# The 3 MB copy of the bias table: issued at the end of the modulation quarters instead of at the seam ahead of the first feed-forward

## What was changed

The wait and the DMA of the table's copy are taken from the seam and stand behind the loop over the quarters, ahead of the copy to `xv`.

```
@@ -858,6 +858,8 @@
                     for b in range(2):
                         act.wait_ge(S("xk_turned"), b + 1)
                         f(xkT[:, 2 * b:2 * b + 2, :].rearrange("p h n -> p (h n)"), PB[6 + b][:, :], ACT.Copy, "xk_out")
+            act.wait_ge(S("rel_row"), 2)
+            act.dma_start(rel_d, relrow[:, :].unsqueeze(1).broadcast_to([NH, P, REL_W])).then_inc(S("rel_out"), 16)
             act.wait_ge(slab_used, 17)
             for r in range(RB):
                 act.activation(xv[:, r, :], PB[6 + r][:, :], ACT.Copy, scale=mem_scale(r)).then_inc(chunk_out, 1)
@@ -1052,8 +1054,6 @@
             last_squared("o", "wout", st.lin - 1)
             post_root("o")
             chunk_left("o")
-            act.wait_ge(S("rel_row"), 2)
-            act.dma_start(rel_d, relrow[:, :].unsqueeze(1).broadcast_to([NH, P, REL_W])).then_inc(S("rel_out"), 16)
 
             def ffn(k, pre, after, more, gain=None):
```

## What the kernel has to compute

```
def first_block(...):
        ada = jax.nn.silu(c) @ w_ada[l] + b_ada[l]
        shift_m, scale_m, gate_m, shift_f, scale_f, gate_f = [...]
        h = rms_norm(x, g_pre_mix[l]) * (1.0 + scale_m) + shift_m
        z = h @ w_in[l]
        ...                                    # attention and gated linear attention
        x = x + gate_m * rms_norm(o, g_post_mix[l])
        h = rms_norm(x, g_pre_ffn[l]) * (1.0 + scale_f) + shift_f
        f = (jax.nn.silu(h @ w_ffn_gate[l]) * (h @ w_ffn_up[l])) @ w_ffn_down[l]
        x = x + gate_f * rms_norm(f, g_post_ffn[l])

def nsa_attention(...):                        # second block
    def head_bias(dist):
        return tab_g[:, :, rel_bucket(dist)]   # a bias for each of 16 heads and each distance
    ...
        s_w = einsum('bqghd,bkgd->bghqk', qg, kw) * scale + head_bias(d_w)
```

## Baseline

| | |
|---|---|
| median of 3 runs | 2633.98 us (2633.96 to 2635.87) |
| the profiled execution | 2634.19 us, of which the span of the trace is 2632.3 us |
| PE, DVE, ACT busy | 2554.6, 2034.6, 1294.5 us |
| the table's copy | issued by ACT at 488.57 us, 35.1 us to landing, 3.15 MB |
| SP's wait for it | at about 1290 us |

### One profiled run, no edit

How to read it: one execution, slowest core, us unless ns; L and a number is a source line. 1 busy time by engine, 2 the same in 40 slices (tenths; PEclk the granted TensorE clock), 3 DMA queues, 4 the chain that set the end, 5 groups by cost and what they waited for, 6 DMA issues and landing times.

```text
span 2632.3 us, 32128 instructions
## 1 busy us (share of the span) xinstructions
PE 2554.6 (97%) x12009; PEld 2111.7 (80%) x12009; DVE 2034.6 (77%) x2093; ACT 1294.5 (49%) x1458; POOL 0.2 (0%) x4
## 2 busy tenths in 40 slices
PE   5999999899999999999999999999999999999999
PEld 4778778788887888887998888887888888888887
DVE  6868788888888888887446666565688888888886
ACT  5344464454444445444445545444654555545554
POOL 0000000000000000000000000000000000000000
PEclk8999999999999999999999999999999999999999
DMA  9979879977776556654854444555456666566664
GB/s 343 365 275 319 322 272 347 235 277 255 254 252 210 194 191 194 201 195 140 243 170 150 146 151 156 170 198 176 160 168 199 192 197 199 192 192 198 199 193 144
DMA packets 268685, 568.22 MB, mean 216 GB/s; under 512 B 10401, under 2 KB 47135, under 8 KB 259248
## 3 DMA queue, kind: packets, MB, share of 16 engines
q1 hardware_dynamic: 266530, 563.83, 63.9%
q10 hardware_dynamic: 2064, 3.15, 1.0%
HBM read 561.69 MB, written 5.24 MB: 215 GB/s over the span
## 4 chain that ended last, share of the span: by engine, by line
PE 81%; DVE 6%; ACT 2%; issue 2%; DMA 1%; DVEq 0%; ACTq 0%
PE bank L1488 15%; PE bank L1490 15%; PE bank L1489 15%; PE bank L1894 9%; PE bank L1896 9%; PE bank L1895 9%; DVE wl L2305 3%; DVE TB L2305 1%; ACT wh L721 1%; DMA raw<-in_w_ffn_up 1%; PE bank L1443 1%; PE bank L2125 1%; PE bank L1862 1%; ACT wh L1123 1%; PE bank L2073 1%
## 5 line engine op out<-in xcount | busy, mean ns | idle before, releaser
L2305 DVE TENSOR_TENSOR wl<-raw,wh 128x2048 fp32r<-128x2048 f32 (+4 forms) x506 | 982.6, 1948 | 393.3 <-ACT wh L721 373.8
L721 ACT ACTIVATE wh<-raw 128x2048 fp32r<-128x2048 f32 (+4 forms) x362 | 678.8, 1875 | 949.3 <-PE bank L1490 685.6
L1488 PE MATMUL bank<-wh,XTh 128*128 128x512 f32 (+4 forms) x1368 | 530.9, 388 | 12.3 <-DVE wl L2305 8.6
L1490 PE MATMUL bank<-wh,XTl 128*128 128x512 f32 (+4 forms) x1368 | 520.8, 381 | 0.0
L1489 PE MATMUL bank<-wl,XTh 128*128 128x512 f32 (+4 forms) x1368 | 519.8, 380 | 0.0
L1894 PE MATMUL bank<-wh,XTh 128*128 128x512 f32 x920 | 363.9, 396 | 5.1 <-DVE wl L2305 4.0
L1896 PE MATMUL bank<-wh,XTl 128*128 128x512 f32 x920 | 358.7, 390 | 0.0
L1895 PE MATMUL bank<-wl,XTh 128*128 128x512 f32 x920 | 358.5, 390 | 0.0
L1488 PEld LDWEIGHTS bank<-wh,XTh 128*128 128x128 f32 x1368 | 258.8, 189 | 62.5 <-DVE wl L2305 10.3
L1490 PEld LDWEIGHTS bank<-wh,XTl 128*128 128x128 f32 x1368 | 258.2, 189 | 43.3
L1489 PEld LDWEIGHTS bank<-wl,XTh 128*128 128x128 f32 x1368 | 258.8, 189 | 40.6 <-issue 0.5
(11 more groups left out here) (364 smaller groups left out, 2917.9 us busy)
## 6 DMA issues: line engine op xcount, KB each, us to landing
raw<-in_w_ada SPq DMA_DIRECT2D x64, 1024.0 KB, 5.2
raw<-in_w_in SPq DMA_DIRECT2D x48, 1024.0 KB, 5.2
raw<-in_w_ffn_gate SPq DMA_DIRECT2D x44, 1024.0 KB, 5.1
raw<-in_w_ffn_up SPq DMA_DIRECT2D x44, 1024.0 KB, 5.2
raw<-in_w_ffn_down SPq DMA_DIRECT2D x44, 1024.0 KB, 5.0
raw<-in_w_gate SPq DMA_DIRECT2D x44, 1024.0 KB, 5.2
raw<-in_w_up SPq DMA_DIRECT2D x44, 1024.0 KB, 5.1
raw<-in_w_down SPq DMA_DIRECT2D x44, 1024.0 KB, 5.1
```

Source lines behind the costliest of these rows:

```text
L721: act.activation(wh[:, st.lin % 2, 0:width], raw[:, st.raw % 4, 0:width], ACT.Copy).then_inc(hi_made, 1)
L1488: pe.matmul(out_, hi_t[:, k, rows], w[0][:, q, :], start=first and q == 0, stop=False)
L1490: mm = pe.matmul(out_, lo_t[:, k, rows], w[0][:, q, :], start=False, stop=last and q == n - 1)
L2305: return dve.tensor_tensor(out_, a, b, op)
```

## A guess before measuring

PE was taken to set the pace, with loads close behind where the copy goes. 25.0 us of idle, 1.6 of clock, 0 for issue and seam make 26.6 us: 2660.6 us, chance 0.80, range 2653 to 2666.

## On the chip

Run time went up by 0.73%.

The changed kernel takes 2654.63 us (median of four runs, 2651.04 to 2657.37) beside 2634.78 us for the kernel before: 1.0073 times as long, with a 95% interval of 1.0061 to 1.0085, which is 16 to 22 us. The forecast was 26.6 us more. The profiled execution is the slowest of the four: its span is 2655.0 us, 22.7 over the span of before.

What follows compares the result with a forecast made beforehand.

Steps and rivals of the forecast that it cites:

- two rivals: Queues taking turns, 2656 us, chance 0.07; part of the stall being made up, 2654 us, chance 0.06.
- the forecast's own 2658 to 2663: 2658: issue waits for the slab copy's end, no clock loss; 2663: clock loss of 3.8 us.
- The issue: End of the quarters: ACT's issue at 176.87 to 177.5, under its last slab copy, costs 0 us.
- Taking the copy from the seam: Ahead of the first feed-forward: no load was late there, so freeing the DMA engines gains 0 us.
- a load issued after the copy stands behind all of it: End of the quarters: S0 and n2 wait for the whole copy, though on another queue; n2 lands at 216.2.
- the term of 25.0 us of idle more than before: Ahead of n2's gate products: PE starts at 219.9 instead of 194.92, idle 25.0 us more.
- the prediction's own sign, weight packets beside the copy's between 182 and 209: Weight packets beside the copy's in that stretch would show the forecast wrong: turns or bandwidth only.
- queues take turns: Engines alternate between copy and loads packet by packet; some 22 us of stall in several pieces, 2656 us; chance 0.07.
- The clock: Behind PE's long idle at n2: restart at the lower clock loses 1.6 us, with 0 and 3.8 as ends.
- part of the stall is made up: From 200 to 480 us, PE's 6.8 us of idle absorbs stall; 19.8 us stay, 2654 us; chance 0.06.
- 25.0 + 1.6 + 0: PE's added idle at n2, clock loss and ACT's issue; with 0 for the seam, 26.6 us in all.

Runs made afterwards that it cites:

- the feed-forward run: Whole copy moved from the seam into the first feed-forward, behind ACT's last slab copy of the first chunk; 2646.46 us, 12 us more than the kernel before.
- The run on SP's queue: Whole copy at the changed kernel's place, but issued by SP ahead of the bias row instead of by ACT; 2666.51 us, 30.5 us more than the kernel before.
- the half by columns: Against the changed kernel: only the first 192 of 384 numbers of every row copied at the end of the quarters, the rest at the seam; 2649.21 us.
- its repeat: The changed kernel measured and profiled once more, nothing altered; 2656.42 us, 1.0063 to 1.0097 times the kernel before.
- half: Against the changed kernel: only 64 of 128 rows per head copied at the end of the quarters, the other half at the seam; 2649.06 us.
- three quarters: Against the changed kernel: only 96 of 128 rows per head copied at the end of the quarters, the last quarter at the seam; 2651.16 us.
- one slab later: Against the changed kernel: whole copy still on ACT's queue, but issued behind ACT's copy of n0; 2652.77 us, 18.6 more than the kernel before.

## Afterwards

### Why the prediction came out as it did

**Where it was right.** The sign, the place and the chain: n2's load is late, ACT's copy, DVE's low half, aT and the gate products follow, and PE loses the time for good. The time of 2654.63 lies in the range of 2653 to 2666, near its low end, which stood there for two rivals and not for the forecast's own 2658 to 2663; that it lies inside is in part luck. The issue cost ACT nothing, though it started 0.7 us ahead of the last slab copy and not just behind its start. Taking the copy from the seam gained nothing: 22.0 us of shift ahead of the seam and 22.0 behind it, and the feed-forward run says the same.

**The step that failed** is "a load issued after the copy stands behind all of it", and with it the term of 25.0 us of idle more than before, which measured 17.6 and 17.7 (PE's idle of 18.02 and 18.11 us less the 0.43 of before). By the prediction's own sign, weight packets beside the copy's between 182 and 209, it was wrong. The rows of before could not show the difference. The slab of the earlier trace rows was issued 20 us into the copy, 15 us ahead of its landing, and about that much stands ahead of a load in any case; its first packet moved at 520.7, when the copy was running out. S0 came 2.3 us into it, and only about half of what was left stayed ahead of it. The run on SP's queue has the strict order that the step assumed, and there the idle is 26.45 us.

**The rival that was too cheaply dismissed** is 'queues take turns'. Its evidence against, 314 packets to none, holds for the first part of the wait, and in the second part the packets go 183 to 185. The rule of the Trainium skill that was weighed there ("DMA: Bandwidth & Descriptors", section "Queues, rings and completion order") has the engines take turns by packets, which agrees with the trace from 198 us on, and not before. The section's packet, though, is a group of descriptors, 9 to 17 typically and 64 at most, drained from one queue before the engine switches; the prediction took it for the profile's packet, which is a single row of 1.5 KB here. If a row is one descriptor, 64 of them at 221 ns each make 14 us, an estimate from the page's ceiling, so the 3 us from 509 to 512 without a weight packet were thin evidence against the rule. No group of one size fits the runs either: 56 rows went ahead of the bias row in the changed kernel and 98 half rows in the half by columns, and from 198 us on it is one for one. The rival's 22 us were nearer to the measured 20 than the forecast's 26.6, but its picture of several short stalls was not what came: there was one stall of 18 us.

**The clock** was sized at 1.6 us, with 0 and 3.8 as ends. PE's work from the restart through the products of n2 took 3.7 us longer than before in the changed kernel, 3.3 in its repeat, and 4.4 with half and with three quarters. (By ACT's copies it is 0.4 less each time, since DVE had S0 in the sum by then and PE followed ACT's copy of n2 sooner.) The gate products took 3.75 us against 1.95, and the products of n2 came back to speed at 222.5, 7.8 us after the restart; the seam's 3.75 us, from which the term was made, was too short.

**The 1.6 us that are gone by n10** look like the rival 'part of the stall is made up', which allowed up to 6.8, and are not. PE's stretch from n9 to n10 starts after an idle of 2.04 us in both kernels, and the granted clock behind it was 0.52 before and is 1.00 now:

```profile
226.64 3.28 PE L1648 MATMUL bank<-CON,Z 128*128 128x128 f32 x16 [2.04 <-DVE Z L2305]
```

```profile
250.07 1.97 PE L1648 MATMUL bank<-CON,Z 128*128 128x128 f32 x16 [2.04 <-DVE Z L2305]
```

All ten profiles have an idle of 2.0 to 2.4 us there. The clock stays up in three of them (the changed kernel, its repeat, one slab later), and these three take 1.6 to 2.1 us less from n9 to n10 than before; in the other runs, where it falls as before, the stretch takes as long as before, to 0.3 us. So no part of the stall shows as made up, and the expectations above that count on 1 to 1.6 us of it rest on the same misreading. Why the clock falls in some executions is open.

**The sum by its terms:** 25.0 + 1.6 + 0 were forecast for the profiled execution. Measured in it: 17.6 + 3.7 = 21.3, with 2.2 of scatter ahead, 1.6 less by the clock at n10 and 0.9 more behind it, 22.7 (the terms are rounded). The medians give 19.9.

### What to carry to other kernels

A large transfer on another queue was not in the background here: loads that were issued behind it waited for it, and the cost was the part of that wait which the loaded buffers did not cover. Look at the place for how long its consumers can run on what has landed, not for idle bandwidth: here a block of 8 us cost nothing that the medians show, 16 us cost 13, and the whole copy was free only at a seam where PE waits for other engines. If a copy must share a stage with loads, put it on another queue than theirs (10 us here), and cut it into pieces that are shorter than the cover; one such piece was tried here, not a row of them in one stage.

### What the runs showed of the hardware

- Two queues did not share the engines from the start. A load whose issue ended while the copy ran moved its first packet some 13.5 us later (13.1 to 14.3), or when the copy was running out, if that came first; from there the queues alternated packet by packet (561 to 557 from 201 to 210 us in the changed kernel).
- The copy ran at 96 GB/s with packets of 1536 bytes and at 92 GB/s with 768 (120 per us), while weight loads alone ran at 385. The copy's rate went by bytes and not by packets. The Trainium skill, "SBUF — State Buffer", section "Door 1: The DMA port swizzle", says that bandwidth depends on how many of the 16 ports the partitions reach; by its formula the table's 16 partitions reach 4, and 4/16 of its 435 GB/s is an estimate of 109. The traces agree, at 0.84 to 0.88 of it; no run here moved the table to other partitions.
- SP's weight issues, 0.35 us long elsewhere, mostly took 3.4 to 4.6 us in the runs with the copy at the end of the quarters (up to 7.4 on the copy's own queue), and 0.34 to 0.37 for the first loads behind the copy when it came one slab later, in the feed-forward or at the seam. What stretches them is open.
- After an idle of 8.7, 10.6, 13, 18 or 26 us PE came back alike, with 3.75 us for the gate products (the granted clock of the changed kernel is 0.50 there, 1.2 GHz), and reached full speed 7.0 to 9.4 us after its restart. After 1.12 us of idle they took 1.95, and the clock fell 2.6 us behind the restart; after 2.04 us it fell in some executions and not in others.
